# Nesting the two weight column blocks outside the four k blocks in the wide transposed projection

## The edit

For one part of the weights, the loop over the two column blocks f becomes the outer one and the loop over the four blocks k the inner one; the 512-column product and the 256-column product of one (f, k) now stand next to each other. The order goes from hi(f0), hi(f1), lo(f0), lo(f1) for each k to hi(f0), lo(f0) for four k, and then hi(f1), lo(f1) for four k. The matmuls, their operands and shapes, and all waits and signals stay the same.

```diff
                     part_ready(v, i, per)
-                    for k in range(4):
-                        b = 4 * q + k
-                        c = [slice(k * HALF + f * P, k * HALF + (f + 1) * P) for f in range(2)]
-                        for f in range(2):
-                            pe.matmul(banks[f], rounded_part(v)[:, c[f]], aT[:, :, b, :], start=b == 0, stop=False)
-                        for f in range(2):
-                            last = pe.matmul(banks[f][:, 0:TOK], rest_part(v)[:, c[f]], aT_hi[:, b, :], start=False,
+                    for f in range(2):
+                        for k in range(4):
+                            c, b = slice(k * HALF + f * P, k * HALF + (f + 1) * P), 4 * q + k
+                            pe.matmul(banks[f], rounded_part(v)[:, c], aT[:, :, b, :], start=b == 0, stop=False)
+                            last = pe.matmul(banks[f][:, 0:TOK], rest_part(v)[:, c], aT_hi[:, b, :], start=False,
                                              stop=b == KB - 1)
                     last.then_inc(w_used, 1)
```

## The computation

```python
def squared_relu_mlp(x, w_up, w_down):
    return jnp.square(jax.nn.relu(x @ w_up)) @ w_down          # 1024 -> 4096 -> 1024

def swiglu(h, w_gate, w_up, w_down):
    return (jax.nn.silu(h @ w_gate) * (h @ w_up)) @ w_down     # 1024 -> 2816 -> 1024, twice
```

## Baseline

| what | value |
|---|---|
| time, median of 3 runs | 891.4 us (890.88 to 891.65) |
| the profiled execution's own time | 891.4 us, span 889.3 us |
| TensorE busy | 880.2 us, 99% of the span |
| TensorE's waits on other engines and DMA that the trace lists, whole span | 5.0 us |
| the chain that ended last | TensorE 93%, VectorE 4%, DMA 2% |
| granted TensorE clock | 1.0 |

### Its profile

The page is one execution under the profiler, slowest core; times in us unless marked ns, Lnnn a source line. Parts: engine busy times, 40 slices in busy tenths (PEclk is TensorE's granted clock), DMA queues, the critical chain, the costliest instruction groups (busy, mean ns, idle before and its releaser), DMA issues.

```text
span 889.3 us, 13261 instructions
## 1 busy us (share of the span) xinstructions
PE 880.2 (99%) x4833; PEld 747.9 (84%) x4833; DVE 694.1 (78%) x735; ACT 501.6 (56%) x673; POOL 29.0 (3%) x52
## 2 busy tenths in 40 slices
PE   8999999999999999999999999999999999999998
PEld 5998878888888799979888888878777888888886
DVE  4698977988888987896888888687797875655655
ACT  5545665565555658756554455465675565545542
POOL 4000110000000100002000000010000000000000
PEclk9999999999999999999999999999999999999999
DMA  6989585899899384565988887536434366556551
GB/s 215 338 270 341 183 302 183 319 364 369 328 332 340 129 284 145 175 202 183 364 310 316 321 313 281 195 114 211 135 118 142 118 208 195 190 189 188 189 192 67
DMA packets 117091, 208.04 MB, mean 234 GB/s; under 512 B 7236, under 2 KB 81068, under 8 KB 111928
## 3 DMA queue, kind: packets, MB, share of 16 engines
q1 hardware_dynamic: 116566, 205.31, 67.1%
q10 hardware_dynamic: 290, 2.10, 0.7%
q0 software_dynamic: 192, 0.05, 0.0%
HBM read 206.39 MB, written 1.05 MB: 233 GB/s over the span
## 4 chain that ended last, share of the span: by engine, by line
PE 93%; DVE 4%; DMA 2%; issue 1%; ACT 1%; SPq 0%; DVEq 0%; ACTq 0%
PE ub L1937 11%; PE tp L1937 10%; PE acc L1837 7%; PE acc L1838 7%; PE acc L1840 7%; PE ub L1939 5%; PE acc L1800 5%; PE tp L1939 5%; PE acc L1802 5%; PE acc L1801 5%; PE tp L1957 4%; PE acc L1957 3%; PE acc L1923 3%; PE acc L1925 3%; PE acc L1924 3%; PE ub L2183 1%
## 5 line engine op out<-in xcount | busy, mean ns | idle before, releaser
L1157 DVE TENSOR_TENSOR w_lo<-w_raw,w_hi 128x1024 fp32r<-128x1024 f32 x283 | 341.8, 1222 | 105.1 <-ACT w_hi L728 104.7
L728 ACT ACTIVATE w_hi<-w_raw 128x1024 fp32r<-128x1024 f32 x283 | 296.8, 1057 | 211.9 <-PE acc L1840 49.8
L1937 PE MATMUL tp<-aT,w_hi 128*128 128x512 f32 x432 | 135.9, 396 | 0.0
L1937 PE MATMUL ub<-aT,w_hi 128*128 128x512 f32 x432 | 135.4, 395 | 0.0
L1837 PE MATMUL acc<-w_hi,hT_hi 128*128 128x512 f32 x284 | 110.8, 390 | 0.8 <-DVE w_lo L1157 0.8
L1838 PE MATMUL acc<-w_lo,hT_hi 128*128 128x512 f32 x284 | 110.6, 389 | 0.0
L1840 PE MATMUL acc<-w_hi,hT_lo 128*128 128x512 f32 x272 | 105.8, 389 | 0.0
L1939 PEld LDWEIGHTS tp<-aT,w_lo 128*128 128x128 f32 x432 | 81.2, 188 | 19.2
L1939 PEld LDWEIGHTS ub<-aT,w_lo 128*128 128x128 f32 x432 | 81.1, 188 | 18.9
L1939 PE MATMUL tp<-aT,w_lo 128*128 128x256 f32 x432 | 84.9, 278 | 0.0
L1939 PE MATMUL ub<-aT,w_lo 128*128 128x256 f32 x432 | 84.9, 278 | 0.0
(11 more groups left out here) (324 smaller groups left out, 1307.9 us busy)
## 6 DMA issues: line engine op xcount, KB each, us to landing
ada_raw<-in_l_ada_w SPq DMA_DIRECT2D x24, 1024.0 KB, 6.7
w_raw<-in_l_ffn_w_gate SPq DMA_DIRECT2D x44, 512.0 KB, 4.7
w_raw<-in_l_ffn_w_up SPq DMA_DIRECT2D x44, 512.0 KB, 3.8
w_raw<-in_l_ffn_w_down SPq DMA_DIRECT2D x44, 512.0 KB, 3.4
w_raw<-in_w_up SPq DMA_DIRECT2D x32, 512.0 KB, 4.8
w_raw<-in_w_down SPq DMA_DIRECT2D x32, 512.0 KB, 5.4
scratch<-in_l_ada_w SPq DMA_DIRECT2D x14, 1024.0 KB, 7.4
w_raw<-in_attn_w_qkv SPq DMA_DIRECT2D x24, 512.0 KB, 6.3
```

The lines of the kernel that those rows point to most:

```text
L728: act.activation(rounded_part(v), w_raw[:, v % SLOTS, :], ACT.Copy).then_inc(hi_done, 1)
L1157: dve.tensor_tensor(rest_part(v), w_raw[:, v % SLOTS, :], rounded_part(v).bitcast(F32), ALU.subtract).then_inc(lo_done, 1)
L1937: pe.matmul(banks[f], rounded_part(v)[:, c[f]], aT[:, :, b, :], start=b == 0, stop=False)
```

## Timing with the edit

Change in run time: +0.58%.

The changed kernel takes 896.45 us (median; 895.84 to 899.04) against 891.52 us before in the same rounds: 4.9 us slower, ratio 1.0058, 95% interval 1.0046 to 1.0069. The profiled execution has a span of 894.1 us where it had 889.3 us.

The account below looks back on a forecast made before the run. TensorE, busy 99% of the span, was taken as the bound. With no work added or removed and at most 1.1 us of excess over the summed parts to win, it forecast 891.4 us, range 889.6 to 893.2 us.

Parts of the forecast that it names:

- The stage is bound by TensorE, and a change of pace goes into the end in full.: Wide products: TensorE busy 99% of the span, no idle time before them, so any pace change reaches the end in full.
- Accumulating into the bank just written costs nothing.: Wide products in the new order: writing the same bank again costs nothing visible in either settled stretch.
- Waits and signals stay as they are.: Wide stage: waits and signals stand where they stood, and the buffers of weights come free at the same times.
- A mixed order costs about the sum of its parts.: Groups of four wide products: two at 0.227 us, two at 0.120 us make 0.693 us; old order 0.696 us.
- If the excess goes with the changes of length, it doubles and the time is 892.6 us.: Wide products: length changes go from two to four per group, doubling the 1.1 us excess; about 892.6 us, within 0.2%.
- a larger cost of a lone short product between two long ones: Wide products in the new order: only this cost, which no row shows, would take the time past 893.2 us.
- Products behind the stage are not touched.: Products of `down` after the wide stage: the forecast sum had no term for them.

## Afterwards

### Why the prediction was wrong

The main cause of the loss: a product of 256 columns now stands alone between two of 512, where two of each length stood together, and in that order TensorE starts products later. Four products take 0.707 us instead of 0.696 us. With the new loops kept but the lengths put back into pairs, eight products in a row into one bank and no token block repeated by neighbours, the kernel took 891.36 us against 891.33 us for the kernel before; with the single turns kept and all lengths made 512, each product took the settled 0.2267 us. Of the differences between the two kernels only the order of unequal lengths is left.

- *The stage is bound by TensorE, and a change of pace goes into the end in full.* Right. The time summed over the wide projection and `down` grew by 5.1 us, the kernel by 4.9 us; with lengths alternating between two banks by 3.3 and 3.1 us, with fours of one length by 2.4 and 2.3 us, with pairs by 0.1 us or less in both.
- *Accumulating into the bank just written costs nothing.* Right. With pairs in one bank the kernel took 891.36 us; and where lengths alternate, three pairs of a long and a short product took 1.06 us in one bank as with two banks in turn.
- *Waits and signals stay as they are.* Right: TensorE waited 5.2 us on others, 5.0 us before.
- *A mixed order costs about the sum of its parts.* This is the step that failed. It took 0.227 us and 0.120 us from settled stretches of one length, found the old order at most 0.003 us per four above their sum of 0.693 us, and took that small excess to hold for the products in any order. The excess belongs to the order: in the changed kernel it is 0.707 - 0.693 = 0.014 us, more than four times as much. The wide projections lost 3.9 us by it. That the old order came so near to the sum was luck: over its whole trace a long product took 232.8 ns to the next start, 6 ns more than settled, and a short one 115.2 ns, 5 ns less, which nearly cancels. In the changed kernel it is 235.9 ns and 116.9 ns, which does not.
- *If the excess goes with the changes of length, it doubles and the time is 892.6 us.* This was the strongest slower case, and it had the right suspect with the wrong size. (The old excess over the whole stage is also 1.0 us by the rows it was taken from, 432 x 0.0022 us, and not 1.1 us; doubled it gives 892.4 us.) The dose is not the number of changes: 8 in sixteen products gave 891.4 us, 14 gave 894.5 us and 16 gave 896.5 us, but 4 gave 893.6 us. The clause that only a larger cost of a lone short product between two long ones, which no row shows, would go past 893.2 us came nearest: the cost came with the lone short products, though against the settled prices the later starts are those behind the long ones.
- *Products behind the stage are not touched.* Implied by a sum that had no term for them, and wrong: `down`, unchanged, lost 1.2 us, since its first ten products run at 0.233 us before the pace falls to 0.227 us. That stretch was two products long before. Its length goes by the last products ahead of it: ten behind one short product, nine behind four, two behind two, and two as well where single turns ended with two short products, each in at least 24 of the 27 stages (all later distances lie between 225 and 228 ns).

The profile before held a hint against adding parts up. A product of 512 columns in the old order was recorded with a mean duration of 395 to 396 ns, in the settled stretches of `down` with 389 ns, so its products were not in the settled state from which the price was taken. The starts show it too:

```profile
250.76 0.40 PE L1939 MATMUL ub<-aT,w_lo 128*128 128x256 f32 x2
250.99 0.63 PE L1937 MATMUL ub<-aT,w_hi 128*128 128x512 f32 x2
251.46 0.39 PE L1939 MATMUL ub<-aT,w_lo 128*128 128x256 f32 x2
```

Two short products take 0.23 us here and two long ones 0.47 us, where the settled prices give 0.24 and 0.453 us.

A first suspect inside TensorE is the load of the weights. In the trace of the changed kernel the weights of a long product begin to load when the short product before it starts, and the long product starts 0.12 us later (start, duration; first the two products, then the loads, each for the next product):

```profile
250.65 0.28 PE L1937 MATMUL ub<-aT,w_lo 128*128 128x256 f32 x1
250.77 0.40 PE L1936 MATMUL ub<-aT,w_hi 128*128 128x512 f32 x1
...
250.65 0.19 PEld L1936 LDWEIGHTS ub<-aT,w_hi 128*128 128x128 f32 x1
250.77 0.19 PEld L1937 LDWEIGHTS ub<-aT,w_lo 128*128 128x128 f32 x1
```

The Trainium skill says in "TensorE: Matmul & The Clock Gate", section "Back-to-back issue gap", that the spacing in a stream of weight loads and matmuls is set by both operations together, and gives about 131 ns for a product of 512 columns. That figure does not hold here, where settled products of 512 columns follow each other in 226.7 ns; what share the load has in it no run shows, as every product has a load of its own. But a load that has only a short product to hide behind can't be the whole story: the distance from a short product to the next start is 116.9 ns in the changed kernel, below the settled 120 ns, and with fours only every fourth long product comes right behind a short one, yet they were slower than pairs, where every second one does. What carries the state from product to product stays open; no run here tries it.

### What to carry to other kernels

Where products of two lengths share a stream that TensorE bounds, their order is worth timing by itself: the same work cost 891.4, 893.6 or 896.5 us by whether lengths came in pairs, in fours or in single turns. The sum of prices read from settled stretches of one length came out below all of these orders; read the start-to-start distances of the mixed stretch itself, and of the ten products behind it.

### What the runs showed of the hardware that was not expected

- The pace of matmuls can depend on products about ten places back. After the single turns, equal products of 512 columns followed each other in 0.233 us on average for ten products and then in 0.227 us, at a granted clock of 1.0 throughout; after fours it took nine, after pairs two. Single turns that ended with two short products needed two as well, so as far as these runs show it is the last products ahead that count.
- The unsettled pace repeats: in the changed kernel three pairs in single turns took 1060 ns in 730 of the 774 places where three follow each other, and the order in pairs came to 302.1 us for all wide projections in two kernels that differ in banks and operands.
- Pairs are a good spot, not a trend: 0.707 us per four products in single turns, 0.695 us in pairs, 0.7025 us in fours, against 0.693 us as the sum of settled prices.
